# Indirect transfers for 96 more tokens' gates, one-hot products for 32, and the selection of picked keys on VectorE

### Which function is being tuned?

```python
q = (xi @ w_q).reshape(n, PEER_HEADS, 2, PEER_KEY_DIM)
s = jnp.einsum('nhpc,hpkc->nhpk', q, sub_keys)
ts, ti = lax.top_k(s, PEER_TOPK)
cand_s = (ts[:, :, 0, :, None] + ts[:, :, 1, None, :]).reshape(n, PEER_HEADS, PEER_TOPK * PEER_TOPK)
cand_i = (ti[:, :, 0, :, None] * PEER_NKEYS + ti[:, :, 1, None, :]).reshape(n, PEER_HEADS, PEER_TOPK * PEER_TOPK)
best_s, best_p = lax.top_k(cand_s, PEER_TOPK)
idx = jnp.take_along_axis(cand_i, best_p, axis=-1)
gate = jax.nn.softmax(best_s, axis=-1)
act = jax.nn.gelu(jnp.einsum('nd,nhkd->nhk', xi, u[idx]), approximate=False)
return jnp.einsum('nhk,nhkd->nd', gate * act, v[idx])
```

### What does the change do?

The table in memory now holds 352 tokens: tiles 1 and 2 and the first 96 tokens of tile 3, whose indirect transfers take 96 lanes. The last 32 tokens keep the one-hot products: 8 groups in place of 32, and one stored slice in place of two. The zeros are stored in 16 parts behind the first 16 items. VectorE multiplies the one-hot places by the keys and sums them with one reduction for each of the two keys, in place of GpSimd's products and its tree of sums, and each batch works out its gates and cells at its own end. A batch is given 13 items in place of 10. GpSimd only clears the zeros and issues transfers, 384 in place of 256.

```diff
-SLICE_TOKENS = 64
-SPREAD_TOKENS = P
+SLICE_TOKENS = 32
+SPREAD_TOKENS = 32
 SCATTERED = DENSE - SPREAD_TOKENS
+LANES = (0, P, P, P - SPREAD_TOKENS)
+PER_PICK, SHIFTED_AT = 13, 9
...
-        TURN, SPREAD_FROM, PER_STEP = 54, 56, 1
+        TURN, SPREAD_FROM, PER_STEP = 61, 63, 1
...
-                if i % 3 < 2 and 2 * (i // 3) + i % 3 < BLANKS:
-                    k, n = 2 * (i // 3) + i % 3, PEER_KEYS // BLANKS
+                if i < BLANKS:
+                    n = PEER_KEYS // BLANKS
...
                 for r in range(K):
-                    at = h * K + r
-                    pool.indirect_dma_start(cells, bass.IndirectOffsetOnAxis(ap=cell_u[:, t, at:at + 1], axis=0),
-                                            pick[:, t, 2, at:at + 1], None, compute_op=ALU.add)\
+                    at, lanes = h * K + r, slice(0, LANES[t])
+                    pool.indirect_dma_start(cells, bass.IndirectOffsetOnAxis(ap=cell_u[lanes, t, at:at + 1], axis=0),
+                                            pick[lanes, t, 2, at:at + 1], None, compute_op=ALU.add)\
                         .then_inc(added[t - 1], 16)
...
-            for b in range(B):
-                pool.wait_ge(S["hot_done"], b + 1)
-                for j in range(2):
-                    last = pool.tensor_tensor(hot[:, j, :, :, :], hot[:, j, :, :, :],
-                                              key_of(b, j).unsqueeze(2).to_broadcast([P, G, K, K]), ALU.mult)
-                chain(last)
-                for w in (8, 4, 2):
-                    chain(pool.tensor_tensor(hot[:, :, :, :, 0:w], hot[:, :, :, :, 0:w], hot[:, :, :, :, w:2 * w],
-                                             ALU.add))
...
-                if b == 1:
-                    pool.wait_ge(S["zeroed"], 16 * BLANKS)
-                if 1 <= b < B - 1:
-                    add_gates(*next(groups))
+            pool.wait_ge(S["zeroed"], 16 * BLANKS)
+            for h in range(HP // 2):
+                for t in range(1, NT):
+                    add_gates(h, t)
...
-                if i >= 18 and (i - 18) % 10 == 0 and (i - 18) // 10 < B:
-                    exp((i - 18) // 10)
+                for b in range(B):
+                    if i == 7 + b * PER_PICK + SHIFTED_AT:
+                        exp(b)
...
-                if b:
-                    finish(b - 1)
-                    find_cells(b - 1)
...
+                for j in range(2):
+                    last = dve.tensor_tensor(hot[:, j, :, :, :], hot[:, j, :, :, :],
+                                             key_of(b, j).unsqueeze(2).to_broadcast([P, G, K, K]), ALU.mult)
+                split_lo()
+                chain(last)
+                for j in range(2):
+                    last = dve.tensor_reduce(picks(b, j).rearrange("p t (h r) -> p t h r", h=2),
+                                             hot[:, j, :, :, :].rearrange("p (t h) r k -> p t h r k", h=2),
+                                             AX.X, ALU.add)
+                split_lo()
+                chain(last)
+                finish(b)
+                find_cells(b)
```

More of the change, by code:

```diff
@@ L1569, in phase_peer @@
         a_out = s.sb("a_out", [P, 4, T])
-        keyT, gateT = s.sb("keyT", [P, 2, P]), s.sb("gateT", [P, P])
+        keyT, gateT = s.sb("keyT", [P, 2, SPREAD_TOKENS]), s.sb("gateT", [P, SPREAD_TOKENS])
         pick = s.sb("pick", [P, NT, 3, P])
-        lane, column = s.sb("lane", [P, 1]), s.sb("column", [P, NT - 2])
-        expert, cell_f = s.sb("expert", [P, NT - 1, P]), s.sb("cell_f", [P, NT - 1, P])
-        row_u, cell_u = s.sb("row_u", [P, P], U32), s.sb("cell_u", [P, NT - 1, P], U32)
+        lane, column = s.sb("lane", [P, 1]), s.sb("column", [P, NT - 1])
+        row_u, cell_u = s.sb("row_u", [P, P], U32), s.sb("cell_u", [P, NT, P], U32)
         a_own, h_own = s.sb("a_own", [P, PICKS]), s.sb("h_own", [P, PICKS])
@@ L1578, in phase_peer @@
             gain = f.sb("gain", [P, KD])
+            expert, cell_f = f.sb("expert", [P, NT, P]), f.sb("cell_f", [P, NT, P])
             keys = f.sb("keys", [P, HP, PEER_KEYS])
@@ L1595, in phase_peer @@
             f = Scope(nc, second, "pg")
-            slices = f.sb("slices", [P, 2, PEER_KEYS, SLICE_TOKENS])
+            slices = f.sb("slices", [P, PEER_KEYS, SLICE_TOKENS])
             hot1, hot2 = f.sb("hot1", [P, 4, SPREAD, 3, P], BF16), f.sb("hot2", [P, 4, SPREAD, P], BF16)
-            gates, gate_16 = f.sb("gates", [P, 3, P]), f.sb("gate_16", [P, P], BF16)
+            gates, gate_16 = f.sb("gates", [P, 3, SPREAD_TOKENS]), f.sb("gate_16", [P, SPREAD_TOKENS], BF16)
         a_in, gate = s.sb("a_in", [P, 4, DENSE]), s.sb("gate", [P, 2, SLICES, QUAD, SLICE_TOKENS])
@@ L1603, in phase_peer @@
         names = ("keys_landed", "w_hi", "w_lo", "item_done", "taken", "scored", "score_taken", "vector_steps",
-                 "sc_used", "shifted", "exped", "hot_done", "hot_used", "picked", "turned", "gpsimd_steps",
+                 "sc_used", "shifted", "exped", "picked", "turned",
                  "hot_ready", "spread", "spread_taken", "gated", "h_hi", "h_lo", "rows_done",
-                 "rows_added", "keys_ready", "blank", "zeroed", "scattered", "places_ready", "h_own_ready", "macs")
+                 "rows_added", "keys_ready", "blank", "slice_stored", "zeroed", "scattered", "places_ready", "h_own_ready", "macs")
         S = {n: s.sem(n) for n in names}
         a_fetched = [s.sem(f"a_fetched{k}") for k in range(2)]
-        added = [s.sem(f"added{t}") for t in range(1, NT - 1)]
+        added = [s.sem(f"added{t}") for t in range(1, NT)]
         row_landed = [s.sem(f"row_landed{k}") for k in range(ROW_SLOTS)]
@@ L1613, in phase_peer @@
         a_stored, a_landed = ([s.sem(f"{n}{k}") for k in range(4)] for n in ("a_stored", "a_landed"))
-        slice_stored = [s.sem(f"slice_stored{k}") for k in range(2)]
         def spreads_after(i):
@@ L1624, in wait_slices @@
         def wait_slices(engine):
-            for k in range(2):
-                engine.wait_ge(slice_stored[k], 16 * len(range(k, SLICES, 2)))
+            engine.wait_ge(S["slice_stored"], 16)
         def picks(b, j):
@@ L1652, in store_hidden, with store_slice @@
                     sp.dma_start(hidden[n, :, :], a_out[:, n % 4, :]).then_inc(a_stored[n % 4], 16)
-            def store_slice(g):
-                sp.wait_ge(S["spread_taken"], (g + 1) * SLICE_TOKENS // SPREAD)
-                sp.dma_start(table[g, :, :, :], slices[:, g % 2, :, :]).then_inc(slice_stored[g % 2], 16)
+            def store_slice():
+                sp.wait_ge(S["spread_taken"], SPREADS)
+                sp.dma_start(table[0, :, :, :], slices[:, :, :]).then_inc(S["slice_stored"], 16)
             def load_hidden(n):
@@ L1682, in on_sync @@
                     store_hidden(i - 1)
-                if i % 3 < 2 and 2 * (i // 3) + i % 3 < BLANKS:
-                    k, n = 2 * (i // 3) + i % 3, PEER_KEYS // BLANKS
+                if i < BLANKS:
+                    n = PEER_KEYS // BLANKS
                     sp.wait_ge(S["blank"], 1)
-                    sp.dma_start(sums[k * n:(k + 1) * n, :, :].rearrange("n j t -> j n t"),
+                    sp.dma_start(sums[i * n:(i + 1) * n, :, :].rearrange("n j t -> j n t"),
                                  zeros[:, :].unsqueeze(1).to_broadcast([P, n, SCATTERED])).then_inc(S["zeroed"], 16)
-                k = i - SPREAD_FROM
-                if k > 0 and k * PER_STEP * SPREAD % SLICE_TOKENS == 0 and k <= SPREADS // PER_STEP:
-                    store_slice(k * PER_STEP * SPREAD // SLICE_TOKENS - 1)
+                if i == SPREAD_END:
+                    store_slice()
                 n = i - DOWN + 6
@@ L1695, in on_gpsimd @@
         def on_gpsimd(pool):
-            chain = Chain(pool, S["gpsimd_steps"])
             def add_gates(h, t):
@@ L1702, in add_gates @@
                 for r in range(K):
-                    at = h * K + r
-                    pool.indirect_dma_start(cells, bass.IndirectOffsetOnAxis(ap=cell_u[:, t, at:at + 1], axis=0),
-                                            pick[:, t, 2, at:at + 1], None, compute_op=ALU.add)\
+                    at, lanes = h * K + r, slice(0, LANES[t])
+                    pool.indirect_dma_start(cells, bass.IndirectOffsetOnAxis(ap=cell_u[lanes, t, at:at + 1], axis=0),
+                                            pick[lanes, t, 2, at:at + 1], None, compute_op=ALU.add)\
                         .then_inc(added[t - 1], 16)
-            groups = iter([(h, t) for h in range(HP // 2) for t in range(1, NT - 1)])
             pool.memset(zeros[:, :], 0.0).then_inc(S["blank"], 1)
-            for b in range(B):
-                pool.wait_ge(S["hot_done"], b + 1)
-                for j in range(2):
-                    last = pool.tensor_tensor(hot[:, j, :, :, :], hot[:, j, :, :, :],
-                                              key_of(b, j).unsqueeze(2).to_broadcast([P, G, K, K]), ALU.mult)
-                chain(last)
-                for w in (8, 4, 2):
```

(49 more changed lines are left out.)

### What did one profiled run look like?

How to read it: one execution, slowest core, us unless ns; L and a number is a source line. 1 busy time by engine, 2 the same in 40 slices (tenths; PEclk the granted TensorE clock), 3 DMA queues, 4 the chain that set the end, 5 groups by cost and what they waited for, 6 DMA issues and landing times.

```text
span 2588.5 us, 33928 instructions
## 1 busy us (share of the span) xinstructions
PE 2552.3 (99%) x12655; PEld 2113.8 (82%) x12655; DVE 1525.7 (59%) x3280; ACT 933.0 (36%) x1522; POOL 1025.2 (40%) x683
## 2 busy tenths in 40 slices
PE   9999999999999999999999999999999999999998
PEld 7887788888888888888888888877977788788887
DVE  4236549997788322226888888843974445433323
ACT  4225533333344322223333333443334442422222
POOL 4321103488888888406777777110360000000000
PEclk9998999999999999999999999999999999999999
DMA  4210357555666766559999999833332134233322
GB/s 156 77 33 33 99 187 231 176 123 147 135 167 155 200 145 143 147 182 322 371 370 371 365 371 371 297 101 82 85 90 63 42 90 137 84 97 98 98 98 74
DMA packets 330947, 427.89 MB, mean 165 GB/s; under 512 B 58720, under 2 KB 246912, under 8 KB 330272
## 3 DMA queue, kind: packets, MB, share of 16 engines
q1 hardware_dynamic: 271392, 358.39, 42.7%
q0 software_dynamic: 59392, 67.34, 10.6%
HBM read 362.59 MB, written 63.05 MB: 164 GB/s over the span
## 4 chain that ended last, share of the span: by engine, by line
PE 84%; ACT 1%; DVE 1%; issue 1%; DMA 0%; ACTq 0%; SPq 0%; DVEq 0%
PE bank L209 27%; PE bank L213 27%; PE bank L212 26%; PE bank L1876 1%; PE bank L2710 1%; PE bank L2685 1%; PE bank L1859 1%; PE bank L2668 0%; PE bank L2708 0%; PE bank L2698 0%; PE bank L563 0%; ACT s_wh L2417 0%; PE bank L2720 0%; ACT s_junk L2500 0%; PE bank L2696 0%
## 5 line engine op out<-in xcount | busy, mean ns | idle before, releaser
L1918 DVE TENSOR_TENSOR pe_wl<-pe_raw,pe_wh 128x1024 fp32r<-128x1024 f32 x270 | 351.5, 1303 | 368.1 <-ACT pe_wh L1774 367.8
L1704 POOL DMA_INDIRECT scratch_sums<-pe_pick,pe_cell_u x256 | 430.4, 1681 | 77.7 <-issue 77.3
L209 PE MATMUL bank<-pe_xh,pe_wh 128*128 128x512 f32 x1152 | 452.9, 393 | 1.1 <-DVE pe_xl L540 1.0
L213 PE MATMUL bank<-pe_xh,pe_wl 128*128 128x512 f32 x1152 | 448.6, 389 | 0.0
L212 PE MATMUL bank<-pe_xl,pe_wh 128*128 128x512 f32 x1152 | 448.5, 389 | 0.0
L1774 ACT ACTIVATE pe_wh<-pe_raw 128x1024 fp32r<-128x1024 f32 x270 | 285.8, 1058 | 304.3 <-PE bank L213 304.3
L2772 DVE TENSOR_TENSOR s_wl<-s_raw,s_wh 128x1024 fp32r<-128x1024 f32 x143 | 179.5, 1257 | 269.1 <-ACT s_wh L2417 267.6
L213 PE MATMUL bank<-pe_wh,pe_hl 128*128 128x512 f32 x768 | 298.8, 389 | 0.0
L209 PE MATMUL bank<-pe_wh,pe_hh 128*128 128x512 f32 x768 | 298.8, 389 | 0.0
L212 PE MATMUL bank<-pe_wl,pe_hh 128*128 128x512 f32 x768 | 298.8, 389 | 0.0
L213 PEld LDWEIGHTS bank<-pe_xh,pe_wl 128*128 128x128 f32 x1152 | 216.2, 188 | 45.7
(11 more groups left out here) (470 smaller groups left out, 4631.2 us busy)
## 6 DMA issues: line engine op xcount, KB each, us to landing
pe_raw<-in_peer_u SPq DMA_DIRECT2D x128, 512.0 KB, 4.1
pe_raw<-in_peer_v SPq DMA_DIRECT2D x128, 512.0 KB, 6.3
scratch_hidden<-pe_a_out SPq DMA_DIRECT2D x128, 256.0 KB, 2.2
pe_a_in<-scratch_hidden SPq DMA_DIRECT2D x128, 192.0 KB, 5.8
s_raw<-in_w_in SPq DMA_DIRECT2D x48, 512.0 KB, 3.8
s_raw<-in_w_gate_up SPq DMA_DIRECT2D x44, 512.0 KB, 3.9
scratch_sums<-pp_zeros SPq DMA_DIRECT2D x16, 1024.0 KB, 6.2
pe_added_gate<-scratch_sums SPq DMA_DIRECT2D x32, 512.0 KB, 8.7
```

Source lines behind the costliest of these rows:

```text
L209: first = pe.matmul(out, lhs[0], rhs[0], start=start, stop=False, skip_group_check=skip)
L213: return pe.matmul(out, lhs[1], rhs[0], start=False, stop=stop, skip_group_check=skip)
L1704: pool.indirect_dma_start(cells, bass.IndirectOffsetOnAxis(ap=cell_u[:, t, at:at + 1], axis=0), pick[:, t, 2, at:at + 1], None, compute_op ...
L1918: dve.tensor_tensor(wl[:, i % RING, :], raw[:, i % RAW, :], wh[:, i % RING, :].bitcast(F32), ALU.subtract).then_inc(S["w_lo"], 1)
```

### What were the times without the change?

| | |
|---|---|
| median of three runs | 2585.82 us (2585.54 to 2588.89) |
| span of the profiled execution | 2588.5 us |
| PE busy | 2552.3 us, 99% |
| DVE busy | 1525.7 us, 59% |
| ACT busy | 933.0 us, 36% |
| POOL busy | 1025.2 us, 40% |
| chain that ended last | PE 84% |

### What happened to the run time?

The kernel now needs 1.2% more time.

The changed kernel takes 2616.35 us (median of 3 runs, 2615.71 to 2618.33) against 2585.82 us before: ratio 1.0119, 95% interval 1.0101 to 1.0137. It is slower by 30.5 us.

The account below looks back on a forecast made before the run. TensorE, at 100%, was taken to bound the stretch. Down products would start near 1186 instead of 1168, so the 18 us saved are lost again and about 18 to 20 more: 2606 us, range 2566 to 2632.

Parts of the forecast that it names:

- 18.2 us go, all on the path: On TensorE in the up items: leaving out 24 of 32 one-hot groups, 0.76 us each, saves 18.2 us.
- VectorE's added selection fits: In the up items: VectorE has room for the selection, since a batch gets thirteen items in place of ten.
- The first transfer near 452 and 2.02 us for each beside a busy VectorE: On GpSimd: transfers start about three items after 433, near 452, at 2.02 us each, 143 by about 740.
- The 96-lane third may be cheaper ... I take half: GpSimd's 128 added transfers: 0.40 us less each if priced by lane, 51 us; half taken, end about 1170, not 1195.
- An estimated 16 us more: Transfers' end to down products: landing, gate load, last up weights, split and last item take 16 us, start near 1186.
- The load of up item 143 stands behind that wait: In SyncE's queue: the last up item's load is held behind the wait for transfers at item 138; no separate size.
- The way to the other side: Rival before the down products: 96-lane transfers cost three quarters or less, last lands by 1130, 2568 us; faster by over 0.2%: 0.27.

### Why was the prediction right?

The forecast was 2606 us, slower by 20, with a range of 2566 to 2632; measured were 2616.35, slower by 30.5. The mechanism held: the transfers end late, the down products wait for them, and that costs more than the one-hot products left out had saved. Two sizes in the sum were off, both the same way.

- **Main cause.** GpSimd's 384 transfers, which add the gates to the table in memory, follow one another from 448.75 to 1177.5 us with no pause but the 0.30 us between two. SyncE waits for all of them before it fetches the gates and issues what stands behind them in its queue, so TensorE stood still once, for 47.8 us. With 2.1 us of slow clock behind the wait and 18.2 us of one-hot products saved, that makes 31.7 us; the kernel was 30.5 us slower. With the 128 added transfers left out and all else of the change kept, the kernel took 2566.14 us; with only 16 of them left out it took 2588.11 us, 28.2 us less than the changed kernel for 27.8 us less on GpSimd. That the start of the down products moves with the last transfer is thereby shown.
- **"18.2 us go, all on the path": right.** 24 groups of one-hot products at 0.76 us each were taken from TensorE. Without the added transfers the kernel was 19.0 us faster than the kernel before. In the changed kernel the gain is there as well, as an earlier start of the wait.
- **"VectorE's added selection fits": right.** With the selection on VectorE, all 32 one-hot groups and no added transfers the kernel took 2587.02 us against 2585.1, by the interval at most 0.2% more. TensorE waited for nothing while VectorE selected; its one wait, 0.6 us, came 250 us later.
- **The first transfer near 452 and 2.02 us for each beside a busy VectorE: close.** It went out at 448.75, and one took 1.95 us up to 700 us (128 in 250). The forecast had 143 out by 740; the trace has 147 between 452 and 740.
- **"The 96-lane third may be cheaper ... I take half": the term that was mis-sized.** Half of a price by lanes meant 0.20 us off each of 128 transfers, 25.5 us in all. It is 0.115 us, 14.7 us in all (1.55 against 1.435 us): a quarter of the lanes fewer takes 7% off. With 64 lanes a transfer took 1.42 us, so the price is nearly that of the transfer and not of its lanes. The forecast end was 1195 at full price and 1170 with half of it off; the last row ended at 1177.5. The 10.8 us that did not come off explain that, less the 3 us that the first transfer went out earlier.
- **"An estimated 16 us more" from the end of the transfers to the down products: too low by 2.4.** From the end of the last row at 1177.5 it was 10.9 us to the last up item and another 7.5 us to the down products, 18.4 in all. The last item ran partly at the granted clock of 0.50 that the wait had left (1.2 GHz), which made it 2.1 us longer than the 5.44 us it takes at 1.00. The forecast had no term for that, and it is nearly the whole of the 2.4. So the down products began at 1195.9 where 1186 was forecast, 9.9 us later, and the time was off by about as much: 2616.35 against 2606.
- **"The load of up item 143 stands behind that wait": true, but not the loss.** The trace names VectorE's split of those weights as the last thing that TensorE waited for. With that one load issued ahead of the wait the last up item ran early, TensorE still waited 45.2 us, and the kernel took 2613.87 us. In that run the first gated up results were ready 41 us after TensorE had stopped, and the first down item's weights, which stood behind the same wait, only 3.6 us after them: the gates are the loss, and the weights no more than those 3.6 us.
- **The way to the other side: as described, but its condition did not hold.** It asked for 96-lane transfers at three quarters of the price or less, so that the last lands by 1130; they took 93% of it. The 2568 us forecast for "nothing waits" is within 2 us of what the kernel takes without the added transfers, 2566.14.

### What carries over to other kernels?

When work moves from a full engine to one that looks half empty, add up the receiving engine's chain from its first possible start to the moment its result is needed, not its busy share: GpSimd's 40% of the span became 43%, and it was late by 48 us. If the price is nearly all per instruction, cutting lanes buys little (14.7 us for a quarter of the lanes of 128 transfers here); the number of transfers is what has to come down. And the releaser that a wait's row names is the last event before the engine went on, here weights at the end of the same queue; when the other operand was ready tells whether it is the cause.

### What did the runs show of the hardware?

- An indirect transfer that adds single float32 values to memory takes GpSimd 1.55 us for 128 lanes, 1.43 for 96 and 1.42 for 64 where nothing lengthens it, with 0.30 us between two.
- Such transfers took longer in the stretch in which VectorE made one-hot matrices. Two kernels with the selection on VectorE and 256 transfers of 128 lanes can be compared between 750 and 900 us: the one with 32 one-hot groups issued 73, and the one with 8 groups, whose one-hot work was over by then, 80, so 2.05 against 1.88 us each. It is not an even slowing: between 750 and 800 us every third transfer of the first kernel takes 2.2 us and the others 1.55, one long one in each item of 6.2 us, while all but two of the second take 1.55. The rows of the first kernel and then of the second (length, POOL busy and transfers, clock, DMA):

```profile
750.00:900.00 150.00, 128.06 (x73) 1.00 0.56 132
```

```profile
750.00:900.00 150.00, 125.92 (x80) 1.00 0.72 158
```

  The Trainium skill ("DMA: Bandwidth & Descriptors", section "SWDGE vs HWDGE vs iDMA") says that GpSimd writes descriptor rings in SBUF which VectorE keeps it out of in its two-port modes. The 9% more per transfer would fit that, but which port mode VectorE was in, no run here shows, and the cause was not tested apart.
- TensorE's granted clock was 1.00 (2.4 GHz) up to the wait of 47.8 us and 0.50 (1.2 GHz) in it. Behind it the first products came 0.43 us apart in place of 0.23, and the item took 2.1 us longer, until the clock was 1.00 again. With 16 transfers fewer and a wait of 19.7 us the clock was 0.50 in the wait as well.
